# One norm batch per chunk for queries and keys: row sums of five pairs, one logarithm and exponential, a spreading matmul behind the rotation

## The edit

The 0.0156 blocks that summed squares (`blk_bf`) give way to `heads_bf`, a 128x256 matrix whose window of 128 columns for pair j puts the two head sums of that pair in rows 2j and 2j+1 (and in 64+2j, 65+2j); the five `qy` matmuls of a chunk add up in one bank. One `qr` per chunk takes logarithm and exponential of that bank. A new `ql` on VectorE splits the result into a bf16 value in rows 0 to 63 and the bf16 rest in rows 64 to 127 (`parts`). A new matmul `qd` for each pair spreads rows 2j and 2j+1 over 64 rows each, value and rest added. A new `zc` on VectorE copies the rotated pair from its bank to SBUF as float32, in the place of the two factors of `qm`, and `rot` multiplies that copy by the bank of `qd`. The costs, ranks, shifts and other constants of the ordering are set to other values; the query store reads the buffer of the pair instead of a ring of four.

```diff

@@ -93,21 +93,21 @@
...
+    "xss": ("PE", 0.22), "pj": ("PE", 1.75), "qy": ("PE", 0.22), "qz": ("PE", 0.45), "qd": ("PE", 0.22),
...
@@ -115,17 +115,17 @@
 QK = (0, 2, 3, 4, 5)
 
 PJ_ORDER = (0, 1, 2, 6, 3, 7, 4, 8, 5, 9, 10, 11, 12, 13)
-EARLY = 56
-SINGLE = 114
-LAG = 0.2105
+EARLY = 54
+SINGLE = 116
+LAG = 0.2
 SWITCH = 1.3
-KB_PER_US = 236.1789
-CAST_WD = ((), (), (), (), (), (), (('both', 0, 2, 0),), (('tap0', 1, 0, 0),))
...
+KB_PER_US = 235.0
+CAST_WD = ((), (), (), (), (), (), (), ())
...
 RES0, RES1 = ('attl', 0, 3), ('out', 0, 7)
-RELEASE_EARLY = -0.4832
-PACE = 3.0213
-C1_AT = ((0, 8), (0, 21), (1, 20), (2, 21))
+RELEASE_EARLY = 0.4337
+PACE = 3.2643
+C1_AT = ((0, 4), (0, 20), (1, 20), (2, 5))
 
 
 def next_of(counts, item):
@@ -155,8 +155,11 @@
             add("pj", g, pos)
             add("ev", g, pos)
             if pos in QK:
-                for kind in ("qy", "qr", "qm", "qz", "rot"):
+                for kind in ("qy", "qm", "qz", "zc", "qd", "rot"):
                     add(kind, g, pos)
+                if pos == QK[-1]:
+                    add("qr", g)
+                    add("ql", g)
             if pos > 1:
                 add("st", g, pos)
         for kind in ("rec", "res", "hss", "hr"):
@@ -241,7 +244,7 @@
     if kind == "x":
         return [("u", g - 1, 2 * item[2] + 1)]
     if kind == "rope":
-        return [("rot", g - 2, 5), ("xsq", 0, 7)]
+        return [("qm", g - 2, 5), ("xsq", 0, 7)]
     if kind == "xsq":
         k = item[2]
         return [("pj", g - 1, XSQ_AT), ("x", g, k // 2), ("xss", g, k - 4) if k > 3 else ("xss", g - 1, k + 4)]
@@ -253,21 +256,27 @@
         return [("xr", g), ("pj", g - 2, 13)]
     if kind == "pj":
         return [("u", g, 7)]
-    if kind in ("ev", "qy", "qr", "qm", "qz", "rot", "st") and item[2] in QK:
+    if kind == "qr":
+        return [("qy", g, QK[-1])]
+    if kind == "ql":
+        return [("qr", g), ("qd", g - 1, QK[-1])]
+    if kind in ("ev", "qy", "qm", "qz", "zc", "qd", "rot", "st") and item[2] in QK:
         pos = item[2]
-        m, o = 5 * g + QK.index(pos), 4 * g + pos - 2
+        m = 5 * g + QK.index(pos)
         if kind == "ev":
-            return [("pj", g, pos), qk_item("qy", m - NQ)]
+            return [("pj", g, pos), qk_item("qy", m - NQ), ("ql", g - 1)]
         if kind == "qy":
             return [("ev", g, pos)]
-        if kind == "qr":
-            return [("qy", g, pos), qk_item("rot", m - NQ)]
         if kind == "qm":
-            return [("ev", g, pos), ("rope", g), qk_item("qz", m - NQ)]
+            return [("ev", g, pos), ("rope", g), ("st", g - 1, pos) if pos else ("rot", g - 1, pos)]
         if kind == "qz":
             return [("qm", g, pos)]
+        if kind == "zc":
+            return [("qz", g, pos)]
+        if kind == "qd":
+            return [("ql", g)]
         if kind == "rot":
-            return [("qz", g, pos), ("qr", g, pos)] + ([("st", (o - 4) // 4, (o - 4) % 4 + 2)] if pos else [])
+            return [("zc", g, pos), ("qd", g, pos)]
         return [("rot", g, pos)]
     if kind == "ev":
         m = 8 * g + item[2] - 6
@@ -409,7 +418,7 @@
     return [("gu", g, min(fc, NFC - 1), 1)]
 
 
-PACE_FROM = 193
+PACE_FROM = 125
 MIX_RING, DOWN_RING = 6, 4
 
 
@@ -548,18 +557,18 @@
     return [("consts",)] + [x for _, x in sorted(order, key=lambda e: e[0])]
 
 
-W_IN_AT = 19.0286
-W_IN_STEP = 1.4517
-
...
-CAST_ROOM = 7.8605
-CAST_AT = 53.8837
-CAST_STEP = 0.6446
+W_IN_AT = 13.8105
+W_IN_STEP = 1.9
+
...
+CAST_ROOM = 4.7643
+CAST_AT = 48.9665
+CAST_STEP = -0.5979
 WORTH = 0.15
 XSQ_AT = 6
 
 SPARE = {'pj': 0, 'xss': 2, 'gate': 0}
-AGE = 0.0228
+AGE = 0.025
 TAIL = 0.02
 FEAR = 0.284
 
@@ -589,13 +598,13 @@
 
 
 
-FREED_BY = {"qy": "qr", "qz": "rot", "mss": "mr", "hss": "hr", "out": "ra"}
+FREED_BY = {"qz": "zc", "qd": "rot", "mss": "mr", "hss": "hr", "out": "ra"}
 
 
 def freed_by(item):
     kind = item[0]
-    if kind == "xss":
-        return ("xr", item[1])
+    if kind in ("xss", "qy"):
+        return ("xr" if kind == "xss" else "qr", item[1])
     if kind == "pj":
         return ("qm" if item[2] in QK else "ev",) + item[1:]
     if kind == "gate":
@@ -754,12 +763,15 @@
         def bank(b, n=512):
             return ps_all[:, b * 512:b * 512 + n]
 
+        def flat(buf):
+            return buf.rearrange("p a b -> p (a b)")
+
         RC0 = Region(arena, 0, 6144)
         PR = RC0.alloc([128, 72], F32)
         DV = RC0.alloc([128, 40], F32)
-        cm_bf = RC0.alloc([128, 2, 128], BF16)
+        cm_bf = RC0.alloc([128, 3, 128], BF16)
         Wg = RC0.alloc([128, 16, 128], BF16)
-        ones_bf, blk_bf = cm_bf[:, 0, :], cm_bf[:, 1, :]
+        ones_bf, heads_bf = cm_bf[:, 0, :], flat(cm_bf[:, 1:3, :])
 
         RKV = Region(arena, RC0.ptr, RC0.ptr + 16384)
         kT, V = [], []
@@ -798,13 +810,15 @@
         ropet = [RA.alloc([128, 2, 512], F32) for _ in range(2)]
         xsq = [RA.alloc([128, 512], BF16) for _ in range(4)]
         rb = RA.alloc([128, 512], F32)
-        sqb = [RA.alloc([128, 512], BF16) for _ in range(NQ)]
-        rsb = [RA.alloc([128, 512], F32) for _ in range(NQ)]
-        cm_qk = RA.alloc([128, 2, 128], BF16)
-        perm_bf, same_bf = cm_qk[:, 0, :], cm_qk[:, 1, :]
-        yb = [RA.alloc([128, 2, 512], BF16) for _ in range(NQ)]
+        sq_pair = RA.alloc([128, 512], F32)
+        sqb = [sq_pair.bitcast(BF16)[:, 512 * i:512 * i + 512] for i in range(NQ)]
+        rsb = sq_pair
+        parts = RA.alloc([128, 512], BF16)
+        cm_qk = RA.alloc([128, 7, 128], BF16)
+        perm_bf, same_bf, spread_bf = cm_qk[:, 0, :], cm_qk[:, 1, :], cm_qk[:, 2:7, :]
+        zb = [RA.alloc([128, 512], F32) for _ in QK]
+        yb = [z.bitcast(BF16).rearrange("p (a b) -> p a b", a=2) for z in zb]
         stg = [RA.alloc([128, 512], F32) for _ in range(4)]
-        qst = [RA.alloc([128, 512], BF16) for _ in range(4)]
 
 
         RD = Region(arena, AD0, ARENA)
@@ -868,6 +882,7 @@
         x_sq, x_ss, x_rs, x_u = signal("x_sq"), signal("x_ss"), signal("x_rs"), signal("x_u")
         proj, v_out, staged = signal("proj"), signal("v_out"), signal("staged")
         q_sq, q_ss, q_rs, q_nm, q_pm, q_rt = (signal("q_" + n) for n in ("sq", "ss", "rs", "nm", "pm", "rt"))
+        q_parts, q_spread, q_zc, spread_in = signal("q_parts"), signal("q_spread"), signal("q_zc"), landing("spread_in")
         scored, exped, weighed, o_out, sum_all, sum_inv = (signal(n) for n in ("scored", "exped", "weighed", "o_out", "sum_all", "sum_inv"))
         tap0, taps, xc_bf = signal("tap0"), signal("taps"), signal("xc_bf")
         gated, tanhed, decayed, squared = signal("gated"), signal("tanhed"), signal("decayed"), signal("squared")
@@ -897,9 +912,9 @@
                     return [(v_out, g + 1)]
                 return [(q_sq, qk_no(g, pos) + 1), (q_nm, 2 * qk_no(g, pos) + 2)] if pos < 6 else [(staged, 8 * g + pos - 5)]
             if kind == "qy":
-                return [(q_rs, 2 * qk_no(g, key[2]) + 1)]
-            if kind == "qz":
-                return [(q_rt, qk_no(g, key[2]) + 1)]
+                return [(q_rs, 2 * g + 1)]
+            if kind in ("qz", "qd"):
+                return [(q_rt if kind == "qd" else q_zc, qk_no(g, key[2]) + 1)]
             if kind == "gate":
                 return [(tanhed, gate_no(*key[1:]) + 1)]
             if kind == "mss":
@@ -1022,17 +1034,22 @@
                             ins = mm(out, lhsT=w_in_bf[:, fc, k, :], rhs=u[:, k, :], start=k == 0, stop=k == 7)
                     ins.then_inc(proj, 1)
                 elif kind == "qy":
-                    m = qk_no(g, item[2])
+                    m, j = qk_no(g, item[2]), QK.index(item[2])
+                    out = bank_free(item[:2]) if j == 0 else bank(bank_of[item[:2]])
+                    q.wait_ge(q_sq, m + 1)
+                    mm(out, lhsT=heads_bf[:, 8 - 2 * j:136 - 2 * j], rhs=sqb[m % NQ], start=j == 0, stop=j == 4).then_inc(q_ss, 1)
+                elif kind == "qz":
+                    m, j = qk_no(g, item[2]), QK.index(item[2])
                     out = bank_free(item)
-                    q.wait_ge(q_sq, m + 1)
-                    mm(out, lhsT=blk_bf, rhs=sqb[m % NQ], start=True, stop=True).then_inc(q_ss, 1)
-                elif kind == "qz":
-                    m = qk_no(g, item[2])
+                    q.wait_ge(q_nm, 2 * m + 2)
+                    mm(out, lhsT=same_bf, rhs=yb[j][:, 0, :], start=True, stop=False)
+                    mm(out, lhsT=perm_bf, rhs=yb[j][:, 1, :], start=False, stop=True).then_inc(q_pm, 1)
+                elif kind == "qd":
+                    j = QK.index(item[2])
                     out = bank_free(item)
-                    q.wait_ge(q_nm, 2 * m + 1)
-                    mm(out, lhsT=same_bf, rhs=yb[m % NQ][:, 0, :], start=True, stop=False)
-                    q.wait_ge(q_nm, 2 * m + 2)
-                    mm(out, lhsT=perm_bf, rhs=yb[m % NQ][:, 1, :], start=False, stop=True).then_inc(q_pm, 1)
```

(89 more changed lines are left out.)

3 lines of the change are left out of this document (removed), and 5 rows, old and new, of the table KINDS.

## What the kernel has to compute

```python
# D_MODEL 1024, BATCH 16, SEQ 2048, HEAD_DIM 64, 8 query heads, 2 kv heads, D_FF 2816
u = rms_norm(h, norm_mix[l])
proj = jnp.einsum('bsd,de->bse', u, w_in[l])          # (B, S, D_IN = 1792)
q, k, v, xl, gl = jnp.split(proj, splits, axis=-1)
q = q.reshape(B, S, N_Q_HEADS, HEAD_DIM)
k = k.reshape(B, S, N_KV_HEADS, HEAD_DIM)
v = v.reshape(B, S, N_KV_HEADS, HEAD_DIM)
q = apply_axial_rope(rms_norm(q, q_norm[l]), cos, sin)
k = apply_axial_rope(rms_norm(k, k_norm[l]), cos, sin)
attn_out = block_attention(q, k, v)                    # softmax(q k^T / 8) v, 128-query blocks
xc = centred_depthwise_conv(xl, conv_w[l], conv_b[l])
y_fwd, y_bwd = ...                                     # RG-LRU in both directions over xc
lru_out = (y_fwd + y_bwd) * jax.nn.gelu(gl)
mixed = jnp.concatenate([rms_norm(attn_out, out_norm_attn[l]),
                         rms_norm(lru_out, out_norm_lru[l])], axis=-1)
h = h + jnp.einsum('bse,ed->bsd', mixed, w_out[l])
u = rms_norm(h, norm_ffn[l])
ff = jax.nn.silu(u @ w_gate[l]) * (u @ w_up[l])
h = h + ff @ w_down[l]

def rms_norm(x, g):
    return x * lax.rsqrt(jnp.mean(x * x, axis=-1, keepdims=True) + EPS) * g
```

## Baseline

| | |
|---|---|
| median of 3 runs | 1873.54 us (1871.81 to 2069.76) |
| the profiled execution: time; span of its slowest core | 1868.69 us; 1866.9 us |
| spans of the 8 cores | 1843.6 to 1866.9 us |
| TensorE matmuls busy | 1706.5 us (91%) |
| ScalarE busy | 1091.7 us (58%) |
| VectorE busy | 959.0 us (51%) |
| GpSimd busy | 270.7 us (15%) |
| chain of waits that ended last | TensorE 69%, ScalarE 11%, DMA 10%, issue 4%, VectorE 4% |

### Profiler output for the unedited kernel

One profiled execution on the slowest core, in us unless ns is written; L12 is line 12 of the kernel. 1 busy time (PEld: TensorE's weight loads), 2 busy tenths in 40 slices (PEclk: granted clock), 3 DMA queues, 4 the chain that ended last, 5 costly groups with the idle time before them and its releaser, 6 DMA issues.

```text
span 1866.9 us, 38171 instructions; the slowest of 8 cores (1843.6 to 1866.9 us)
## 1 busy us (share of the span) xinstructions
PE 1706.5 (91%) x15314; PEld 706.0 (38%) x15314; DVE 959.0 (51%) x1237; ACT 1091.7 (58%) x1368; POOL 270.7 (15%) x295
## 2 busy tenths in 40 slices
PE   5999877856798989889999899999999999999998
PEld 2444322311233333333333334444444444444443
DVE  2555565765637476362263632576754565444231
ACT  3777997999677987987779767463221131131110
POOL 2223334452001112110011100130000000000000
PEclk9999978878899999999999999999999999999999
DMA  9786797998655455463443653577896675755622
GB/s 183 207 224 197 158 163 139 153 153 168 179 150 125 130 138 179 141 180 108 127 136 117 170 153 104 163 216 224 238 297 184 191 237 154 224 168 166 185 75 84
DMA packets 168809, 312.19 MB, mean 167 GB/s; under 512 B 32704, under 2 KB 45248, under 8 KB 168640
## 3 DMA queue, kind: packets, MB, share of 16 engines
q1 hardware_dynamic: 130832, 248.22, 47.3%
q0 software_dynamic: 37808, 61.54, 15.8%
HBM read 282.64 MB, written 70.12 MB: 189 GB/s over the span
## 4 chain that ended last, share of the span: by engine, by line
PE 69%; ACT 11%; DMA 10%; issue 4%; DVE 4%; SPq 1%; POOL 0%; POOLq 0%; DVEq 0%; ACTq 0%
PE ps_all L991 33%; PE ps_all L993 16%; PE ps_all L1022 7%; PE ps_all L1050 5%; ACT arena L1171 5%; PE ps_all L1066 4%; DMA arena<-gl_d 2%; DMA arena<-xT 2%; DMA arena<-rs_d 2%; PE ps_all L1072 2%; DMA lr_d<-arena 1%; ACT arena L1183 1%; DMA gl_d<-arena 1%; ACT L1171 1%; ACT L1195 1%
## 5 line engine op out<-in xcount | busy, mean ns | idle before, releaser
L991 PE MATMUL ps_all<-arena 128*128 128x512 bf16 x3050 | 661.1, 379 | 1.4 <-ACT arena L1124 0.7
L1171 ACT ACTIVATE arena<-ps_all 128x1024 bf16<-128x1024 f32 x512 | 499.1, 1030 | 98.9 <-PE ps_all L1050 97.1
L991 PEld LDWEIGHTS ps_all<-arena 128*128 128x128 bf16 x3050 | 298.0, 98 | 361.3 <-issue 2.7
L993 PE MATMUL ps_all<-arena 128*32 128x512 bf16 x6744 | 401.0, 384 | 12.4 <-DVE arena L1382 9.3
L1223 ACT ACTIVATE arena<-ps_all 128x512 f32<-128x512 f32 x176 | 105.4, 599 | 402.0 <-PE ps_all L991 346.8
L993 PEld LDWEIGHTS ps_all<-arena 128*32 128x32 bf16 x6744 | 181.9, 98 | 202.1 <-issue 29.3
L1382 DVE SCALAR_TENSOR_TENSOR arena<-arena,ps_all 128x512 f32<-128x512 f32 x176 | 120.5, 685 | 253.2 <-ACT arena L1223 253.0
L1050 PE MATMUL ps_all<-arena 64*128 64x512 bf16 x1024 | 172.8, 399 | 81.6 <-ACT arena L1171 80.6
L1022 PE MATMUL ps_all<-arena 128*128 128x512 bf16 x832 | 204.9, 394 | 10.9 <-DVE arena L1271 4.6
L1389 DVE SCALAR_TENSOR_TENSOR arena<-arena,ps_all 128x512 bf16<-128x512 f32 x176 | 120.7, 687 | 113.4 <-PE ps_all L993 76.8
L1066 PE MATMUL ps_all<-arena 128*32 128x512 bf16 x2048 | 165.6, 402 | 7.3 <-DVE arena L1279 6.7
(11 more groups left out here) (73 smaller groups left out, 1349.9 us busy)
## 6 DMA issues: line engine op xcount, KB each, us to landing
...
arena<-wd_s SPq DMA_DIRECT2D x128, 352.0 KB, 3.6
...
```

The source lines that it names most:

```text
L991: return mm(out, lhsT=w, rhs=rhs, start=start, stop=stop)
L993: ins = mm(out[32 * f:32 * f + 32, :], lhsT=w[:, 32 * f:32 * f + 32], rhs=rhs, start=start, stop=stop)
L1171: q.at(act(out=Pb[i % NPB], in_=bank(pair(i)[0], 1024), func=AF.Exp, scale=0.125)).then_inc(exped, 1)
```

## Expected

ScalarE was taken to bound the second sequence's projections beside attention, TensorE nearly everywhere else; 13 us gained less 4 us for spread matmuls is 9 us, from 1873.5 to 1865 us, 8 in 10 between 1840 and 1905.

## Measured

New time over old: 1.0178, so slower.

| | before | changed |
|---|---|---|
| median of 5 runs | 1871.81 us | 1904.65 us |
| ratio to the kernel before | | 1.0178 (95%: 1.0153 to 1.0204) |
| profiled execution, span of the slowest core | 1866.9 us | 1905.3 us |
| TensorE busy / idle | 1706.5 / 160.4 us | 1716.4 / 188.9 us |
| ScalarE busy; table loads | 1091.7 us; 102 | 1028.8 us; 84 |

The changed kernel is 1.8% slower, although ScalarE has 63 us less to do.

The account below looks back on a forecast made before the run.

Parts of the forecast that it names:

- rows can't price them: All items' order: changed ranks, shifts, pacing and cast places move it; given no price, only a range widened more to slow.
- ScalarE bounds the stretch behind 200 us: Second sequence's projections beside attention and recurrence: ScalarE bounds; TensorE waits 52.6 us for exponentials from 200 to 500 us.
- half of its saved time would be gained there (13 us): Bounded stretch: of 25 to 29 us of ScalarE saved, half counts, 13 us, as scores also wait for banks and pacing.
- in the first sequence the batch would cost and bring little: First sequence: TensorE is full, so ScalarE's time there is worth little; no size given.
- rotated queries come later: Each chunk's norm: rotated queries and keys come later, as all five wait for one batch; no size given.
- VectorE has room: VectorE: 40 copies and 8 splits add 37 us, where it is 31 of 50 us busy.
- The strongest way to the other side: Attention start or mixer to feed-forward switch: further wait of 52.6 us gives 1920 us; slower by over 2% 0.10.
- The spread matmuls, copies and splits: TensorE: 40 spread matmuls, 8 us, about half in idle gaps; VectorE: 40 copies and 8 splits, 37 us.
- what ScalarE saves: ScalarE: 32 of 40 logarithm and exponential pairs go, 42 us; fewer table loads, 4 to 8 us in the bounded stretch.

Follow-up runs that it names:

- each half alone: Kernel before with only the changed kernel's assumed durations, ranks and shifts: ratio 1.0168; with only its limits, pacing, assumed delays and cast places: 1.0376.

## Review

### Why the prediction was wrong

The forecast was 1865 us, 9 us less than before, in a range from 1840 to 1905 us; the kernel took 1904.65 us, at the very end of that range, and is slower: 1.0178 (1.0153 to 1.0204) of the kernel before.

**The main cause is the order that the new ordering constants lay, and not the work that the change adds or takes away.** The kernel before with its norms left as they were, and with the ranks, assumed durations, limits and pacing of the changed kernel, took 1907.76 us: 1.0219 (1.0192 to 1.0247) of the kernel before. It does the work of the kernel before in another order, and its first matmul of the output projection comes at 515.1 us in place of 489.2 us (521.7 us in the changed kernel). Between that kernel and the changed one stands the batch alone, and it moves the time by 1.0178 / 1.0219 = 0.996 (0.992 to 1.000 with both intervals), some 8 us less. The step of the prediction that failed is the one that said of the constants that rows can't price them, and then put them into the sum as zero. They were worth some 40 us with the old norms.

How much of the loss is given to which part hangs on the sequence in which they are counted. The batch with the old constants took 1.0413 times the time of before, and from there the new constants take 2.3% back. So it is shown that the new constants are enough for the whole loss and that the batch costs nothing beside them; it is not shown that the batch costs nothing in every order.

Where that order loses is shown. The busy time of TensorE from 0 to 200, 200 to 400 and 400 to 700 us, kernel before:

```profile
0.00:200.00 200.00, 172.44 (x873) 77.06 (x877) 94.98 (x138) 135.47 (x216) 52.88 (x93) 0.97 0.81 199
200.00:400.00 200.00, 154.86 (x875) 54.69 (x867) 125.10 (x120) 180.28 (x227) 84.56 (x86) 0.84 0.85 155
400.00:700.00 300.00, 246.95 (x3342) 89.88 (x3346) 176.28 (x212) 245.61 (x285) 43.37 (x22) 0.94 0.62 148
```

the old norms with the new constants:

```profile
0.00:200.00 200.00, 168.66 (x858) 76.52 (x858) 94.33 (x138) 133.51 (x211) 51.60 (x92) 0.98 0.81 204
200.00:400.00 200.00, 154.73 (x837) 56.78 (x833) 118.24 (x110) 165.73 (x212) 82.22 (x80) 0.83 0.84 140
400.00:700.00 300.00, 228.27 (x2951) 80.94 (x2951) 175.95 (x195) 230.73 (x268) 47.60 (x30) 0.89 0.56 142
```

and the changed kernel:

```profile
0.00:200.00 200.00, 152.43 (x745) 69.39 (x746) 94.61 (x144) 82.10 (x134) 43.14 (x79) 0.92 0.76 181
200.00:400.00 200.00, 172.08 (x973) 64.42 (x971) 150.72 (x156) 169.55 (x219) 90.53 (x90) 0.94 0.78 156
400.00:700.00 300.00, 224.95 (x2863) 79.49 (x2866) 176.88 (x198) 229.09 (x265) 53.53 (x34) 0.87 0.57 144
```

| TensorE idle, us | before | old norms, new constants | changed |
|---|---|---|---|
| 0 to 200 us | 27.6 | 31.3 | 47.6 |
| 200 to 400 us | 45.1 | 45.3 | 27.9 |
| 400 to 700 us | 53.1 | 71.7 | 75.1 |
| whole span | 160.4 | 185.0 | 188.9 |

These are the slowest cores of the profiled executions. Over the eight cores the means of the three kernels are 26.4, 32.6 and 43.0 us idle up to 200 us, 48.0, 45.7 and 32.6 us from 200 to 400 us, and 50.8, 64.0 and 65.4 us from 400 to 700 us. The profile of the old norms with new constants is of an execution of 1898.73 us, 9 us under that kernel's median, so the batch is priced by the ratios and not by the last row.

- *That ScalarE bounds the stretch behind 200 us, and half of its saved time would be gained there (13 us)*: this held. From 200 to 400 us the two kernels with the same constants differ by 45.3 - 27.9 = 17.4 us of idle TensorE time, and by 13.1 us in the mean of eight cores.
- *That in the first sequence the batch would cost and bring little, since TensorE is full*: this failed. From 50 to 150 us TensorE stood idle 0.6 us in the kernel before, 3.7 us with the new constants and single norms, and 15.2 us in the changed kernel. Up to 200 us the batch costs 47.6 - 31.3 = 16.3 us at the same constants, some 10 us in the mean of eight cores. About half of it comes from the stores: GpSimd issues them in order, the query stores waited 81.6 us up to 450 us for products behind the batch (42.7 us with single norms and the new constants, 7.0 us in the kernel before), and held stores whose staging buffers ScalarE needed (33.2 us of waits). With the query stores moved behind the others on GpSimd alone, 38.3 us are idle up to 200 us, 9.3 us less. Of the 16.3 us, 6.9 fall in the first 50 us, where moving the stores changed nothing; what makes these stays open. The prediction said that rotated queries come later, and that VectorE has room; it did not ask what stands behind them in GpSimd's queue. What is won behind 200 us was lost ahead of it.
- *The strongest way to the other side (attention starts later, or more gaps before the feed-forward, 1920 us)*: this happened, at 1904.65 us. The first score came at 207.2 us (150.9 before), the first output matmul at 521.7 us (489.2 before), and 32.5 of the 38.4 us of span lie before that matmul. Of the two the second goes with the time here: with new constants on old norms the first score came only 20 us later (171.1 us), and the time was the same.
- *The spread matmuls, copies and splits, and what ScalarE saves*: these sizes held. Between the two kernels with the same constants the VectorE work is 1000.1 - 964.9 = 35.2 us (37 forecast), and ScalarE has 1073.8 - 1028.8 = 45.0 us less (42 and 4 to 8 forecast). Table loads went from 102 to 88 with the new constants and from 88 to 84 with the batch. The 40 spread matmuls are busy 12.7 us, with what overlaps others counted in (8 forecast); TensorE's whole busy time differs by 4.2 us at the same constants and by 9.9 us from the kernel before.

What the new order does from 400 us on is in part one recurring wait. ScalarE has four staging buffers for recurrence inputs and gates, and GpSimd's queue carries their stores together with the casts of the feed-forward weights. On the slowest core of the kernel before, ScalarE waits for none of these stores between 340 and 450 us, and at most 1.6 us on any other core. In the three kernels with old norms and all or some of the new constants it waits 19.5, 19.5 and 15.7 us for one of them, and 12.1 us in the changed kernel. With old norms and all new constants TensorE waits 17.3 us behind it (8.3 us or more on every core), which is nearly all of the 71.7 - 53.1 = 18.6 us by which its idle time from 400 to 700 us grew. In the changed kernel, where that idle time grew by 22.0 us, TensorE waits 12.0 us behind it on the slowest core, but only 2 to 9 us on the other seven. And the wait isn't the whole loss: with the query stores moved it fell to 3.4 us, with TensorE not waiting behind it, and the time was still 1.0152 of before; with the new limits and pacing alone it was 15.7 us, the shortest of the three kernels with old norms, and the loss was the largest, 3.8%.

Casts issued from 360 to 415 us took 25 to 27 us each to land (medians) in the changed kernel and in the one with old norms and all new constants. They were slow in the kernel before too, where six casts of 704 KB took 22.6 us and gate stores 22.2 us (medians). What differs is when the stores come: the last gate store is issued at 389.1 us in the kernel before, at 420.3 us in the changed one and at 430.4 us with old norms and new constants. By the Trainium skill, "DMA: Bandwidth & Descriptors", section "Anatomy of one DMA — SWDGE (gpsimd) path", a transfer issued by GpSimd takes about 2.0 us plus bytes / 436e3, which for 256 KB would be an estimated 2.6 us. The trace comes near it for the shortest of these stores (2.3 us) and not for the rest: half of them take over 7.1 us in the changed kernel and one 25.7 us, so the measurement decides here.

That the casts are what holds the stores is shown by moving six of them behind the last store: the wait went, the recurrence-input stores landed in 2.5 us in place of 21.8 us (medians, 360 to 415 us), and the last gate store came 13.6 us earlier. That a better place for them isn't simply later is shown by the same run: GpSimd then stood 31.1 us in issuing a cast, the recurrence stood behind it, and the time was 1.0326 of the kernel before.

Open: whether the batch, with constants fitted to it as those of before are fitted to the single norms, would be faster than the kernel before. The 0.996 at equal constants speaks for a small gain, though its interval reaches 1.000; the 1.0413 at the old ones shows that it hangs on the order. Which single constant is to blame wasn't tried either; each half alone costs 1.7% and 3.8%, and both together 2.2%.
